# Two-block network on one core: order of VectorE and ScalarE work around four stages, and the owner of three low-part subtractions

## What was changed

Seven edits. (1) The first product, `q0`, runs pass by pass (high x high over all rows first, then high x low, then low x high) and waits for each part when it is first used, instead of row by row behind the low part of the activations. (2) The four calls of `root_table` go. (3) On VectorE the norm of the first block comes ahead of `s5_weights` and `s5_inputs` instead of behind them. (4) The rope angles and the S5 skips move from ahead of the S5 steps into step 0, and ScalarE's sines behind the first `eqk` eviction. (5) In the RG-LRU gates, each pair of decay tiles comes ahead of the input gate instead of behind it. (6) The low part of the weights `om0.0` and (7) the eight low parts of the RG-LRU output are subtracted by GpSimd instead of VectorE; ScalarE rounds the first four output tiles ahead of those weights.

```diff
@@ -512,7 +512,7 @@
         HEAD = {"A": (0, 4, 1, 5, 2, 6, 3, 7), "E": tuple(range(HEADS))}
         NT_ATT = {"A": TL + TC, "E": TL}
         EQ_ORDER = (0, 2, 1, 3)
-        LO_BY_V = ("em0.0", "em0.1", "em1.0", "om0.0")
+        LO_BY_V = ("em0.0", "em0.1", "em1.0")
         E_FILL = {0: ("ev", 0, 0), 1: ("s5y",), 2: ("ev", 1, 0), 3: ("yt",), 4: ("glu", 0), 6: ("glu", 1), 8: ("ev", 0, 1),
                   10: ("ev", 1, 1), 12: ("glu", 2), 14: ("glu", 3), 16: ("ev", 0, 2), 18: ("ev", 1, 2), 20: ("ev", 0, 3),
                   22: ("ev", 1, 3), 26: ("em", 0), 28: ("em", 1), 30: ("em", 2)}
@@ -586,7 +586,7 @@
                     last.then_inc(filled, 1)
                 used_with_unit()
 
-            def split_chunk(name, pieces, kt=KD, by="a"):
+            def split_chunk(name, pieces, kt=KD, by="a", wait_lo=True):
 
                 chunk(pieces, kt)
                 n = len(chunks) - 1
@@ -599,6 +599,8 @@
                 hi_list.append(name)
                 splits.append((n % WSLOTS, kt, w_hi, wload[n % WSLOTS], wcount[n % WSLOTS], by, hi_done, len(hi_list)))
                 pe.wait_ge(hi_done, len(hi_list))
+                if not wait_lo:
+                    return w_hi, w_lo
                 by_v = sum(x in split_no for x in LO_BY_V)
                 if name in LO_BY_V:
                     pe.wait_ge(sem("w_lo_v"), by_v)
@@ -847,9 +849,29 @@
                 return [("rows", (64 * g, 64 * g + 64, 0, 4), wt[256 * g:256 * g + 256, :].rearrange("(k p) n -> p k n", p=DH)) for g in range(2)] + \
                     [("rows", (0, P, 4, KD), wt[AW:D, :].rearrange("(k p) n -> p k n", p=P))]
 
-            for c in range(2):
-                split_f(f"q{c}", head_columns(0, c),
-                        "a", True, H_HI, H_LO, "a", None if c else sem("h_lo"))
+            hi, lo = split_chunk("q0", head_columns(0, 0), wait_lo=False)
+            ps = take("q0.lat", "a")
+            for n, (wv, act_parts, made_) in enumerate(((hi, H_HI, "h_hi"), (hi, H_LO, "h_lo"), (lo, H_HI, "h_hi"))):
+                if n == 2:
+                    pe.wait_ge(sem("w_lo"), len(splits))
+                for k in range(KD):
+                    pe.wait_ge(sem(made_), k + 1)
+                    for m in range(2):
+                        last = pe.matmul(ps[:, m * L:(m + 1) * L], wv[:, k, m * P:(m + 1) * P], act_parts[:, k, 0:L],
+                                         start=n == 0 and k == 0, stop=n == 2 and k == KD - 1)
+            last.then_inc(filled, 1)
+            ps = take("q0.ctx", "a")
+            for m in range(2):
+                ms, o = slice(m * P, (m + 1) * P), ps[:, m * LC:(m + 1) * LC]
+                for k in range(KD):
+                    if m == 0:
+                        pe.wait_ge(sem("h_lo"), KD + k + 1)
+                    pe.matmul(o, hi[:, k, ms], H_HI[:, k, L:LT], start=k == 0, stop=False)
+                    pe.matmul(o, hi[:, k, ms], H_LO[:, k, L:LT], start=False, stop=False)
+                    last = pe.matmul(o, lo[:, k, ms], H_HI[:, k, L:LT], start=False, stop=k == KD - 1)
+            last.then_inc(filled, 1)
+            used_with_unit()
+            split_f("q1", head_columns(0, 1), "a", True, H_HI, H_LO)
             split_f("kv", cols(wab, 512), "a", True, H_HI, H_LO)
             mod_next(0)
             split_f("ga0", head_columns(768, 0), "a", True, H_HI, H_LO)
@@ -1801,16 +1823,12 @@
                     if t and n:
                         square_x(n, t - 1, junk)
 
-            def root_table():
-
-                act.activation(SM[:, 350:351], EPS_RMS, ACT.Sqrt)
-
             def out_squares(i, name, c, t, junk):
 
                 act.wait_ge(*tile_done(name, c, t))
                 square_part(i, c, t, tile_bank(name, c, t), junk)
 
-            C_JUNK, E_JUNK, F_JUNK = (view(at, n, D, name="junk") for at, n in ((w + 17408, 1), (w + 15360, 1), (x_at + 4 * D, TL)))
+            C_JUNK, E_JUNK, F_JUNK = (view(at, n, D, name="junk") for at, n in ((w, 1), (w + 15360, 1), (x_at + 4 * D, TL)))
             for t in range(TL):
                 act.wait_ge(sem("y_var"), t + 1)
                 act.activation(SM[:, 96 + t:97 + t], SM[:, 105 + 2 * t:106 + 2 * t], ACT.Sqrt, bias=EPS_LN).then_inc(sem("y_root"), 1)
@@ -1839,13 +1857,14 @@
             for k in range(2):
                 act.activation(SBR4[k][:, :, :, :], SBB[k].unsqueeze(2).to_broadcast([P, PAIRS, CH, SC_]),
                                ACT.Copy).then_inc(sem("s5_rep"), 1)
-            act.wait_ge(sem("rope_arg"), 1)
-            link(act.activation(COSP, COSP, ACT.Sin))
-            act.activation(SINP, SINP, ACT.Sin).then_inc(sem("rope_tab"), 1)
             for st, c in enumerate(EQ_ORDER):
                 if st == 1:
                     act.wait_ge(*fill_of("sk1"))
                 pair(f"eqk{c}.lat", EQK, c, 0)
+                if st == 0:
+                    act.wait_ge(sem("rope_arg"), 1)
+                    link(act.activation(COSP, COSP, ACT.Sin))
+                    act.activation(SINP, SINP, ACT.Sin).then_inc(sem("rope_tab"), 1)
                 if st > 1:
                     s5_gelu(st - 2)
             s5_gelu(2)
@@ -1894,7 +1913,6 @@
             for t in range(E_WOVEN, TL):
                 out_squares(0, "em", 0, t, E_JUNK)
             hi_upto("em1.1")
-            root_table()
             squares(lambda t: out_squares(0, "em", 1, t, E_JUNK), 2, E_JUNK)
             if stop <= 3:
                 return
@@ -1959,11 +1976,11 @@
             act.wait_ge(*read_of("rgr3"))
             act.wait_ge(sem("rg_sp"), 1)
             for h in range(4):
-                gate("i", h, RGI, ACT.Tanh, 0.5, HALF_BI)
                 for t in range(2 * h, 2 * h + 2):
                     act.activation(RTH[:, t, :], RA[:, t, :], ACT.Tanh, scale=SM[:, 224 + t:225 + t]).then_inc(sem("rg_tanh"), 1)
                     act.wait_ge(sem("rg_tanh"), t + 1)
                     act.activation(RA[:, t, :], RA[:, t, :], ACT.Exp, scale=SM[:, 232 + t:233 + t]).then_inc(sem("rg_a"), 1)
+                gate("i", h, RGI, ACT.Tanh, 0.5, HALF_BI)
             for t in range(8):
                 act.wait_ge(sem("rg_msq"), t + 1)
                 act.activation(RM[:, t, :], RM[:, t, :], ACT.Sqrt, scale=0.25).then_inc(sem("rg_mult"), 1)
@@ -1978,8 +1995,10 @@
                 act.activation(R_HI[:, t, :], RM[:, t, :], ACT.Copy).then_inc(sem("rg_out_hi"), 1)
 
             pair("rz2.lat", RZG, 2, 0, ACT.Gelu_apprx_tanh)
+            for t in range(4):
+                out_hi(t)
             hi_upto("om0.0")
-            for t in range(6):
+            for t in range(4, 6):
                 out_hi(t)
             pair("rz3.lat", RZG, 3, 0, ACT.Gelu_apprx_tanh)
             hi_upto("om0.1")
@@ -2634,10 +2652,10 @@
             for t in range(TL):
                 last = y1_join(0, t)
             link(last)
+            dve.wait_ge(sem("bc_in"), 64)
+            tile_norms(y1_norm, 1, C_DIAG, HT, V_NPRE)
             s5_weights()
             s5_inputs()
-            dve.wait_ge(sem("bc_in"), 64)
-            tile_norms(y1_norm, 1, C_DIAG, HT, V_NPRE)
             if stop <= 2:
                 return
 
@@ -2756,12 +2774,6 @@
 
             s5_turned_c()
             s5_powers()
-            dve.wait_ge(sem("pos_in"), 16)
-            link(dve.tensor_copy(A1, EPOS.bitcast(I32)))
-            link(dve.tensor_scalar(A1, A1, colt(0), None, ALU.mult))
-            sine_args(A1, SINP, COSP, A2, "rope_arg")
-            dve.wait_ge(sem("rope_arg"), 1)
-            s5_skips()
             for k in range(2):
                 s5_turned(f"sw{k}0", SWT[k][:, 0:8, :])
             for u in range(2):
@@ -2777,7 +2789,14 @@
             for st in range(S5_STEPS):
                 s5_step(st)
                 if st == 0:
+                    dve.wait_ge(sem("s5_h"), 1)
+                    dve.wait_ge(sem("pos_in"), 16)
+                    link(dve.tensor_copy(A1, EPOS.bitcast(I32)))
+                    link(dve.tensor_scalar(A1, A1, colt(0), None, ALU.mult))
+                    sine_args(A1, SINP, COSP, A2, "rope_arg")
+                    dve.wait_ge(sem("rope_arg"), 1)
                     s5_readout()
+                    s5_skips()
                     dve.wait_ge(sem("rope_tab"), 1)
                 if st == 1:
                     for u in range(2):
@@ -2966,25 +2985,10 @@
                 dve.wait_ge(sem("rg_gated"), t + 1)
                 link(dve.tensor_tensor(RGI[:, t, :], RGI[:, t, :], RM[:, t, :], ALU.mult))
                 link(dve.tensor_tensor_scan(RXC[:, t, :], RA[:, t, :], RGI[:, t, :], 0.0, ALU.mult, ALU.add))
-            def out_lo(t):
-
-                dve.wait_ge(sem("rg_out_hi"), t + 1)
-                dve.tensor_tensor(R_LO[:, t, :], RM[:, t, :], R_HI[:, t, :], ALU.subtract).then_inc(sem("rg_out_lo"), 1)
-
             for t in range(8):
-                if t == 2:
-                    slot, kt, w_hi, _, _, _, done, count_ = splits[split_no["om0.0"]]
-                    dve.wait_ge(done, count_)
```

(18 more changed lines are left out.)

## The program it belongs to

```python
def first_block(...):                 # layer 0: ab_layer, layer 1: c_layer
    q, k, v, ... = split_cols(modulate(x, shift, scale) @ w_in, widths)   # also for 256 context tokens
    ...                               # window attention, gated linear recurrence in layer 1
    x = layer_norm(ALPHA * x + gate * y, ln_g, ln_b)

def second_block(x, positions, ...):
    for layer in range(2):
        hn = rms_norm(x, norm_mix_pre[layer])
        mix = even_mixer(hn, positions, ...) if layer == 0 else odd_mixer(hn, ...)
        x = x + rms_norm(mix, norm_mix_post[layer])
        hn = rms_norm(x, norm_ffn_pre[layer])
        x = x + rms_norm(swiglu(hn, ...), norm_ffn_post[layer])
    return x

def even_mixer(xn, positions, ...):   # dilated attention with partial rope, beside an S5 state-space mixer
    ...
def odd_mixer(xn, ...):               # RG-LRU: conv, two gates, scan, then
    y = h * jax.nn.gelu(z[..., LRU_WIDTH:])
    return y @ w_out
```

## Where the time went without the edit

| | before |
|---|---|
| time, median of 3 (us) | 2346.97 (2346.45 to 2347.92) |
| the profiled execution's own time / its span (us) | 2346.97 / 2345.2 |
| busy share: PE, PEld, DVE, ACT, POOL | 93%, 75%, 46%, 29%, 34% |
| granted TensorE clock, mean over the span | 0.977 |

### One profiled run, no edit

The page is one execution under the profiler, slowest core; times in us unless marked ns, Lnnn a source line. Parts: engine busy times, 40 slices in busy tenths (PEclk is TensorE's granted clock), DMA queues, the critical chain, the costliest instruction groups (busy, mean ns, idle before and its releaser), DMA issues. The chain is left out here.

```text
span 2345.2 us, 28077 instructions
## 1 busy us (share of the span) xinstructions
PE 2188.8 (93%) x11735; PEld 1760.2 (75%) x11735; DVE 1079.0 (46%) x1662; ACT 669.4 (29%) x1035; POOL 786.9 (34%) x373
## 2 busy tenths in 40 slices
PE   4999888989999999998898899999998999999998
PEld 3887777866686767886855678888887688888886
DVE  1113664653656565657995543111126684111114
ACT  3223233324545454542112432100113353000111
POOL 1421113401322333325500015553544234554453
PEclk7999999999999999999899999999999999999999
DMA  9232113422111111113111112322322222232322
GB/s 301 70 116 77 55 55 113 123 90 90 36 36 37 36 36 37 36 55 99 41 36 54 55 55 72 103 95 91 108 90 90 82 98 72 90 108 90 94 95 81
DMA packets 174797, 187.47 MB, mean 80 GB/s; under 512 B 25600, under 2 KB 153936, under 8 KB 174544
## 3 DMA queue, kind: packets, MB, share of 16 engines
q1 hardware_dynamic: 164720, 175.42, 24.0%
q10 hardware_dynamic: 9376, 8.16, 1.2%
q0 software_dynamic: 576, 2.10, 0.2%
HBM read 183.56 MB, written 2.10 MB: 79 GB/s over the span
## 5 line engine op out<-in xcount | busy, mean ns | idle before, releaser
L3018 POOL TENSOR_TENSOR weights_lo<-weights_raw,weights_hi 128x2048 fp32r<-128x2048 f32 (+1 forms) x101 | 458.1, 4536 | 858.5 <-ACT weights_hi L1421 662.2
L698 PE MATMUL ring<-input_hi,weights_hi 128*128 128x512 f32 x784 | 305.4, 389 | 4.1 <-POOL weights_lo L3018 4.1
L700 PE MATMUL ring<-input_hi,weights_lo 128*128 128x512 f32 x784 | 305.1, 389 | 0.0
L699 PE MATMUL ring<-input_lo,weights_hi 128*128 128x512 f32 x784 | 305.0, 389 | 0.0
L2845 DVE CAST weights_hi<-weights_raw 128x2048 fp32r<-128x2048 f32 (+1 forms) x72 | 87.6, 1216 | 366.5 <-PE ring L700 174.3
L3006 POOL TENSOR_TENSOR h_w<-h_p 128x512 f32<-128x512 f32 x56 | 72.0, 1286 | 414.9 <-PE ring L1009 310.9
L982 PE MATMUL obank<-acts,weights_raw 128*128 128x512 f32 x384 | 178.5, 619 | 0.0
L698 PEld LDWEIGHTS ring<-input_hi,weights_hi 128*128 128x128 f32 x784 | 147.2, 188 | 36.2 <-issue 5.8
L700 PEld LDWEIGHTS ring<-input_hi,weights_lo 128*128 128x128 f32 x784 | 147.2, 188 | 30.6
L699 PEld LDWEIGHTS ring<-input_lo,weights_hi 128*128 128x128 f32 x784 | 147.2, 188 | 30.4
L991 PE MATMUL obank<-weights_raw,acts 128*128 128x256 f32 x640 | 143.2, 381 | 0.0
(11 more groups left out here) (464 smaller groups left out, 4394.4 us busy)
## 6 DMA issues: line engine op xcount, KB each, us to landing
weights_raw<-in_w_ada SPq DMA_DIRECT2D x24, 1024.0 KB, 5.3
weights_raw<-in_ffn_w_gate SPq DMA_DIRECT2D x22, 1024.0 KB, 5.4
weights_raw<-in_ffn_w_up SPq DMA_DIRECT2D x22, 1024.0 KB, 5.3
weights_raw<-in_w_in_c SPq DMA_DIRECT2D x20, 1024.0 KB, 5.1
weights_raw<-in_ffn_w_down SPq DMA_DIRECT2D x16, 1024.0 KB, 5.0
weights_raw<-in_w_in_ab SPq DMA_DIRECT2D x9, 1024.0 KB, 6.8
weights_raw<-in_ev_w_in SPq DMA_DIRECT2D x8, 1024.0 KB, 5.4
weights_raw<-in_od_w_in SPq DMA_DIRECT2D x8, 1024.0 KB, 5.3
```

What stands on the lines that cost most here:

```text
L698: pe.matmul(o, hi[:, k, ms], xh[:, k, t0:t0 + n], start=k == 0, stop=False)
L699: pe.matmul(o, hi[:, k, ms], xl[:, k, t0:t0 + n], start=False, stop=False)
L700: last = pe.matmul(o, lo[:, k, ms], xh[:, k, t0:t0 + n], start=False, stop=k == KD - 1)
L3018: pool.tensor_tensor(W_LO[slot][:, 0:kt, :], WR[:, slot, 0:kt, :], w_hi[:, 0:kt, :], ALU.subtract).then_inc(sem("w_lo"), 1)
```

## On the chip

New time over old: 1.0067, so slower.

| | before | after |
|---|---|---|
| time, median (us) | 2347.44 (2346.45 to 2348.06) | 2365.51 (2356.86 to 2365.84) |
| the profiled execution's own time / its span (us) | 2346.97 / 2345.2 | 2361.89 / 2360.1 |
| granted TensorE clock, mean over the span | 0.977 | 0.974 |

The change makes the kernel slower: ratio 1.0067, interval 1.0051 to 1.0084, which is 12 to 20 us of 2347. The two profiled spans differ by 14.9 us.

The account below looks back on a forecast made before the run. The prediction took TensorE (93% busy) to bound the kernel, so an edit counts only where TensorE stands still for it. Its terms, -1 + 2 + 3.5 + 2.5 = +7 us, gave 2354 us, range 2344 to 2361.

Parts of the forecast that it names:

- The sum: Whole kernel: -1 at the first product, +2 in S5, +3.5 for table loads, +2.5 at the RG-LRU output, +7 us.
- the list is as long as before: S5 stage: VectorE's reordered list keeps its length, with some new gaps for transposes; a loss of 2 us.
- only change places: S5 stage: rope angles and skips merely move within the same VectorE list; counted in that stage's 2 us loss.
- The strongest way to the other side: S5 stage: the norm's earlier end moves GpSimd's tables elsewhere, VectorE's list becomes some 12 us shorter, giving 2342 us.
- A stall of 2.5 us: RG-LRU output: GpSimd subtracts four tiles, then the low weights, ending near 1920.5, so `om` waits 2.5 us.
- Table loads: Norms: four loads of 1.283 us fall between squares and root, partly overlapped; 0.9 us each, about 3.5 us lost.
- The first product: At `q0`: the new pass order fills TensorE's wait for GpSimd, whose list the second product still needs; 1 us gained.

## Review

### Why the prediction was wrong

The direction was right (slower, forecast with a chance of 0.62), the size was not: 2354 us with a range up to 2361 was forecast, 2365.5 us measured. The sum said +7 us, and the measured change is +12 to +20, with 14.9 between the two profiles.

**The main cause** is two stages in which TensorE was made to wait for work of VectorE and GpSimd that takes longer or comes later. In the S5 stage the new order of VectorE's work costs 5.1 us in the trace; with the norm moved ahead and the angles and skips moved back, and nothing else, the kernel was 4.7 to 10.8 us slower. At the RG-LRU output, the low parts handed to GpSimd cost 5.9 us in the trace; with that hand-over alone it was 5.2 to 10.8 us slower. The input gates hold TensorE back by 1.7 us, which it would otherwise have stood at the RG-LRU output (with the hand-over alone that stage lost 8.4 us in the trace), and the last norm costs 1.3. The first product gives 1.5 us back, and 3.2 us less 0.8 come from stretches that the change leaves alone, where executions differ by as much without any edit. Run alone, the three groups of edits (S5 order, hand-over, gates with the early roots) lose 0.33%, 0.34% and 0.18%, together about 20 us; less 1.5 at the first product and 1.7 that gates and hand-over share, that is about 17, and 12 to 20 were measured.

- **S5 stage: "the list is as long as before", 2 us lost. This is the first step that failed.** VectorE's list in that stage changed its length, as its operations ran beside other work of GpSimd: the stage lost 5.1 us, and 5.9 with the norm moved ahead alone. Ahead of the norm, `s5_weights` and `s5_inputs` took 7.4 us; behind it they fell onto GpSimd's tables, 128x512 operations of 1.0 to 1.3 us one after the other, and took 19.1. VectorE's operations of 128x16 with two inputs, 0.17 us alone, took 0.8 to 1.13 when they started behind one of GpSimd's, and ended within 0.04 us of its end. The powers, which had stood beside the tables, became shorter, 20.2 to 12.2 us, so that 3.7 us of list was left as loss, with waits for what comes behind it. With the first block's norm ahead and the tables filled with constants the S5 weights and inputs took 7.2 us and the kernel was 7 to 15 us faster than before, where it had been 2.1 to 8.2 us slower: the loss comes from the tables. How much of that gain the order brings isn't shown, as the old order was not run without the tables.
- The Trainium skill, "SBUF — State Buffer", section "SBUF: two separate sides", says that the port pair which VectorE and GpSimd share is an exclusive lock that goes to the one that starts first, for the whole instruction, and that a VectorE operation with two SBUF inputs is caught by it against a GpSimd operation that reads SBUF. The trace agrees: behind a start of GpSimd's the ends lie 0.02 to 0.04 us apart, and one that started 0.01 us ahead of GpSimd's next took 0.17 us.
- **That the rope angles and the S5 skips "only change places" within the list was wrong too.** They had filled VectorE's time while TensorE transposed. Moved behind the first input products, their 12.8 us lay where TensorE waits for VectorE. With that move alone VectorE stood 9.9 us for the transposes, TensorE's waits in the stage grew by 8.0 us, and the kernel lost 5.4 to 12.9 us.
- **The strongest way to the other side** that was named, GpSimd's S5 tables falling elsewhere and VectorE's list 12 us shorter, was half right: the tables left the powers (8.0 us gained), but took the small operations instead (11.7 us lost). It asked what the tables would leave and not what they would meet.
- **RG-LRU output: right mechanism, size off.** A stall of 2.5 us was forecast for `om`, from four low tiles of 1.2 us that GpSimd starts at 1911 and weights of 4.65. With the hand-over alone the stall was 5.84 us. The weights took 4.50. The tiles took 6.70 us instead of 4.8: VectorE's products ran beside them (1.17 us each instead of 0.69), and without such a neighbour a tile took 1.27. And they started some 1.5 us later than forecast: in the kernel before, ScalarE rounds the first tile only from 1911.80 to about 1912.4. To the 2.6 us from 1917.87, where `om` starts in the kernel before, to the forecast end at 1920.5, the late start adds 1.5 and the tiles 1.9, and the weights take off 0.15, which makes 5.85. In the whole change the stall was 4.18 us, as TensorE came 1.7 us later. The sum had no term for TensorE's clock behind the stall: granted 0.76 over the next 7.1 us, 24 matmuls instead of 32, 1.7 us.
- **Table loads: 0.9 us for each of four norms, 3.5 us in all, was too much.** At the three norms inside, the load of 1.28 us lies in time for which TensorE does not wait: with the early root taken out and the gates' order changed, TensorE's lag (the start of a matmul, less its start in the kernel before) was the same ahead of and behind each of them to 0.1 us. Only the last norm, which ends the kernel, shows it in full, 1.28 us. The Trainium skill, "ScalarE: Activation LUTs", section "What ACT_TABLE_LOAD costs", gives about 1283 ns for the load and about 1380 ns for a drain, 2.66 us for a switch; the load agrees, but here it starts 0.02 us behind the accumulator's read and the root 0.01 us behind the load, so the measured 1.28 us decides.
- **The gates, which were not counted, held TensorE back by 1.7 us.** ScalarE evicts the input gate's tile only behind two decay tiles and a table load, and TensorE waits 2.7 us for that tile. With this order and without the early roots the kernel was 1.6 to 7.1 us slower. In the whole change these 1.7 us shorten the stall at `om` (4.18 us instead of 5.84), so there they are not a loss on top of it.
- **The first product gained 1.5 us where 1 was forecast**, and the second product starts with the end of GpSimd's list, as was said. The lag there was -2.3 us, but 0.8 of it stood already ahead of the first product. At the norm of the first block this gain was no longer there: 3.2 us were lost in stretches that the change leaves alone, where the trace has 51.2 us at 1.2 GHz, half speed, instead of 44.4, which makes 3.4 us. What moved the clock there was not settled. Such differences arise without an edit: in six other runs the lag at that place lay between -2.5 and +7.7 us with nothing changed ahead of it.

### What to carry to other kernels

Before operations change places, ask what the other engine runs at their new place: here an operation of 0.17 us cost up to 1.13 us beside a GpSimd operation that it had to sit out, and a list of many small ones went from 7.4 to 19.1 us. Work that fills an engine's wait for another costs little where it stands; moved to where TensorE waits for that engine, 12.8 us of it cost 12 here. For a handed-over operation take its duration beside the neighbour that it will run with, and give a new standstill of TensorE a second term for the clock behind it.

### What was not expected of the hardware

- Two-input VectorE operations of 128x16 took 0.8 to 1.13 us when they started behind one of GpSimd's 128x512 operations, and 0.17 us without them. A larger one pays as well: 128x512 took 1.5 us instead of 0.69, and one output product 3.43 us beside a GpSimd subtraction of 4.51 us. It ended 0.56 us behind that subtraction:

```profile
1926.81 3.43 DVE L2991 TENSOR_TENSOR r_th<-r_xc,r_z 128x512 f32<-128x512 f32 x1 [2.75 <-ACT r_z L1429]
```

- Waits of 4.2 and 5.8 us of TensorE were followed by granted clocks of 0.76 and 0.69, so that the stage lost 1.4 times the wait's length (5.9 / 4.2 and 8.4 / 5.8). The wait of 4.8 us in the S5 stage was followed by 0.69 over the next 5.5 us.
